# An encoder step on one core: the first head pair of tiles 3 to 5 is loaded where the block weights lay, from the middle of the row products

**Profiler page.** The page is one execution under the profiler, slowest core; times in us unless marked ns, Lnnn a source line. Parts: engine busy times, 40 slices in busy tenths (PEclk is TensorE's granted clock), DMA queues, the critical chain, the costliest instruction groups (busy, mean ns, idle before and its releaser), DMA issues.

```text
span 4369.4 us, 36478 instructions
## 1 busy us (share of the span) xinstructions
PE 3400.2 (78%) x11284; PEld 1990.7 (46%) x11284; DVE 3099.9 (71%) x6059; ACT 790.8 (18%) x1362; POOL 1825.7 (42%) x1558
## 2 busy tenths in 40 slices
PE   5766849878878397783898666898998989889880
PEld 2434445545446254452454455444444444444440
DVE  1143130156788888886689899788888888888896
ACT  1141020124113211232121244110000001101000
POOL 0000000045555566621223322566666666666674
PEclk8877979989999698895899777999999999999995
DMA  6201113288898899955777765999999999999996
GB/s 276 73 23 63 39 60 108 99 326 301 318 315 286 279 383 364 364 180 170 231 238 256 238 181 179 377 409 409 408 403 398 409 405 399 410 393 409 409 399 225
DMA packets 456964, 1224.53 MB, mean 280 GB/s; under 512 B 41189, under 2 KB 185973, under 8 KB 454717
## 3 DMA queue, kind: packets, MB, share of 16 engines
q0 software_dynamic: 221184, 805.40, 49.0%
q1 hardware_dynamic: 129040, 205.62, 13.5%
q10 hardware_dynamic: 106560, 211.35, 12.9%
HBM read 1159.89 MB, written 62.33 MB: 280 GB/s over the span
## 4 chain that ended last, share of the span: by engine, by line
DVE 26%; PE 22%; DMA 20%; issue 9%; POOL 4%; ACT 3%; SPq 1%; ACTq 0%; DVEq 0%; POOLq 0%
DMA expert_rows<-in_expert_u,expert_index 10%; PE ps_all L1960 10%; DVE expert_rows L2801 9%; POOL expert_rows L2570 4%; DMA expert_rows<-in_expert_v,expert_index 3%; DVE acc L2819 3%; PE ps_all L1159 2%; DVE keep L2232 2%; PE ps_all L1983 2%; DMA hT<-in_w_blk 2%; PE ps_all L1147 1%; PE ps_all L1409 1%; DMA x_rows<-side 1%; PE ps_all L1372 1%; DMA score_rows<-side 1%
## 5 line engine op out<-in xcount | busy, mean ns | idle before, releaser
L2570 POOL DMA_INDIRECT expert_rows<-in_expert_u,expert_index x768 | 891.4, 1161 | 1093.0 <-DVE acc L2819 407.4
L2570 POOL DMA_INDIRECT expert_rows<-in_expert_v,expert_index x768 | 922.8, 1202 | 816.1 <-DVE dots L2801 471.8
L2819 DVE SCALAR_TENSOR_TENSOR acc<-expert_rows,weights,acc 128x1024 f32<-128x1024 f32 x756 | 943.4, 1287 | 128.1 <-DMA expert_rows<-in_expert_v,expert_index 125.2
L2801 DVE CUSTOM_DVE_ANT_0 expert_rows<-expert_rows,h_rows_sb 128x1024 f32<-128x1024 f32 x768 | 916.5, 1221 | 75.3 <-DMA expert_rows<-in_expert_u,expert_index 66.8
L2279 PE MATMUL ps_all<-branchT,side 128*128 128x512 f32 x1536 | 732.3, 629 | 136.4 <-DVE side L2244 134.3
L2270 PE MATMUL ps_all<-hT,branchT 128*128 128x384 f32 x2048 | 682.6, 487 | 13.7 <-DMA branchT<-in_expert_uT 13.7
L1960 PE MATMUL ps_all<-hT,side 128*128 128x384 f32 x1600 | 551.5, 502 | 57.2 <-ACT hT L2041 18.5
L2279 PEld LDWEIGHTS ps_all<-branchT,side 128*128 128x128 f32 x1536 | 304.6, 202 | 525.3 <-issue 340.4
L2270 PEld LDWEIGHTS ps_all<-hT,branchT 128*128 128x128 f32 x2048 | 389.8, 190 | 312.3 <-issue 74.8
L1960 PEld LDWEIGHTS ps_all<-hT,side 128*128 128x128 f32 x1600 | 311.5, 196 | 279.1 <-ACT hT L2041 19.1
L2259 PE MATMUL ps_all<-keep 128*128 128x128 f32 x768 | 147.1, 361 | 82.8 <-DVE keep L2232 53.3
(11 more groups left out here) (384 smaller groups left out, 3831.9 us busy)
## 6 DMA issues: line engine op xcount, KB each, us to landing
branchT<-in_expert_uT ACTq DMA_DIRECT2D x128, 512.0 KB, 7.2
branchT<-in_expert_vj ACTq DMA_DIRECT2D x128, 512.0 KB, 9.7
side<-in_w_blk SPq DMA_DIRECT2D x60, 512.0 KB, 5.5
w_mod_ring<-in_w_mod SPq DMA_DIRECT2D x12, 2048.0 KB, 17.3
gate_rows<-branchT ACTq DMA_DIRECT2D x12, 2048.0 KB, 10.4
keep<-gate_rows ACTq DMA_DIRECT2D x32, 768.0 KB, 12.6
side<-in_w_oT SPq DMA_DIRECT2D x24, 512.0 KB, 4.3
side<-in_w_pqT SPq DMA_DIRECT2D x24, 512.0 KB, 5.9
```

What stands on the lines that cost most here:

```text
L2570: pool.indirect_dma_start(rows[:, r % ROWS, :], None, io[table], bass.IndirectOffsetOnAxis(ap=eidx[:, q % 3, k:k + 1], axis=0)).then_inc(r ...
L2801: dve.tensor_tensor_reduce(rows[:, r % ROWS, :], rows[:, r % ROWS, :], h2[:, :], 1.0, 0.0, ALU.mult, ALU.add, dot[:, j, k:k + 1]).then_inc ...
L2819: dve.scalar_tensor_tensor(own, rows[:, r % ROWS, :], wgt[:, j, k:k + 1], own, ALU.mult, ALU.add).then_inc(row_used, 1)
```

**Old kernel.**

- time, median of 3 runs: 4363.56 us
- profiled execution: its time, its span: 4371.27 us, 4369.4 us
- busy: PE, DVE, POOL, ACT: 3400.2, 3099.9, 1825.7, 790.8 us
- row products on PE (L1159, 592 ns each): 240, from 1153.3 us on
- pieces of the span: see below

**Computes.**

```python
h = rms_norm(x) * g_norm1 * (1.0 + sc1) + sh1
z = h @ w_in + b_in                      # queries, keys, values, gates of both branches
qa, ka = rms_norm(aq) * g_qa, rms_norm(ak) * g_ka
ha, hb, state = token_mix(...)           # A: 8 heads of 64, softmax over all earlier tokens;  B: mLSTM
merged = sigmoid(ga) * (ha @ w_pa) + sigmoid(gb) * (hb @ w_pb)
x = x + gt1 * (merged @ w_o)
h2 = rms_norm(x) * g_norm2 * (1.0 + sc2) + sh2
y = peer(h2)                             # per token and head: 16 of 16384 experts, rows of expert_u and expert_v
return x + gt2 * y
```

**Modification.** Slot 0 of tiles 3 to 5 moves to the front of `hT` and slot 1 to `branchT`; for tiles 6 and 7 the slots stay. SP loads slot 0 at the ninth row product, after the stores of the blocks and of the five rows of values (`sync_values`), not behind all stores. VectorE blanks slot 0 at the old place without the wait for row stores, and slot 1, with that wait, at the second attention beat. TensorE waits for 6 blanks before the first pair and for 12 before the second. The beat "projected" gets cost 0 instead of 6, which moves what follows against the gather units.

```diff
+    def sync_values(self, sp):
+        for j in range(2):
+            sp.wait_ge(self.blk_stored[j], self.BLOCKS // 2 * 16)
+            sp.wait_ge(self.row_stored[j], (self.TILES + 1 - j) // 2 * 16)
...
-        self.pair = (pair(branchT), pair(hT))
+        self.pair = (pair(branchT), pair(hT)) if earlier else (pair(hT), pair(branchT))
...
-    def vector_blank(self, dve):
-        for q, _, _ in self.pair:
-            for hh in range(2):
-                other = slice((1 - hh) * AD, (2 - hh) * AD)
-                for i in range(self.NL):
-                    dve.memset(self.slot(q, hh, i)[other], 0.0).then_inc(self.s.blanked, 1)
+    def vector_blank(self, dve, p):
+        q = self.pair[p][0]
+        for hh in range(2):
+            other = slice((1 - hh) * AD, (2 - hh) * AD)
+            for i in range(self.NL):
+                dve.memset(self.slot(q, hh, i)[other], 0.0).then_inc(self.s.blanked, 1)
...
-            if b == 0:
-                pe.wait_ge(self.s.blanked, self.past["blanked"] + 4 * self.NL)
+            if b in (0, self.U):
+                pe.wait_ge(self.s.blanked, self.past["blanked"] + (b // self.U + 1) * 2 * self.NL)
...
-    beats.append(("projected", 0, 6, 0, 0))
+    beats.append(("projected", 0, 0, 0, 0))
...
                 if kind == "row":
                     project.sync_row(sp, n)
+                    if n == 2 * Project.TILES - 2:
+                        project.sync_values(sp)
+                        later[0].sync_pair(sp, 0)
                 if kind == "projected":
                     project.sync_end(sp)
-                    later[0].sync_pair(sp, 0)
...
                         if c == 0:
                             dve.wait_ge(project.blk_psum, Project.BLOCKS)
-                            for j in range(2):
-                                dve.wait_ge(project.row_stored[j], (Project.ROWS + 1 - j) // 2 * 16)
...
-                        L.vector_blank(dve)
+                        L.vector_blank(dve, 0)
+                        if c:
+                            L.vector_blank(dve, 1)
+                        yield
+                    if kind == "attend" and c == 0 and n == 1:
+                        for j in range(2):
+                            dve.wait_ge(project.row_stored[j], (Project.ROWS + 1 - j) // 2 * 16)
+                        L.vector_blank(dve, 1)
                         yield
```

**Forecast.** TensorE's order of beats was taken to bound the kernel, from last row product through store and load to first scores. A start 14.7 us earlier, less 1.5 us for shifted beats, gave 13 us net: 4350.5 us, between 4337 and 4362.

**Effect.** Run time stayed within half a per cent, up by 0.36%.

The changed kernel takes 4380.89 us (median of 13 runs, 4366.65 to 4390.69), the kernel before 4363.56 us (13 runs, 4350.51 to 4372.47): ratio 1.0036, 95% interval 1.0025 to 1.0047. It is slower, by about 17 us.

The account below looks back on a forecast made before the run.

Parts of the forecast that it names:

- What bounds the kernel there, and what the stores cost: Ahead of the first scores TensorE's order of beats bounds; TensorE idles 18.84 us for the load, VectorE 5.84 for stores.
- The sum of the start, 14.7 us earlier: First scores start near 1260.6 us instead of 1275.3, with an addition, two weighted sums and six memsets left in front.
- The shifted beats fall at other places: In attention, VectorE busy 213.76 of 246 us, beats land elsewhere between dots and sums: 1.5 us taken off.
- The strongest way to the other side: VectorE's mLSTM steps set later behind the gather's sums; one more TensorE wait eats gain, about 4372 us; slower: chance 0.10.
- Slot 1 brings no new wait: At attention, slot 1 still waits for the stores, but TensorE needs it only six score groups later: no new wait.
- The clock, hoped to stay up for an idle time of some 4 us: Before the first scores, TensorE's clock may not fall to 0.58, which could give back a microsecond or two.

**Why the prediction was wrong.**

The forecast was 4350.5 us, 13 us faster; it came out at 4380.89 us, slower by a ratio of 1.0036. The main cause is the one-number edit that the prediction took for a detail: the cost of the beat "projected", 0 in place of 6. (A beat is a step of the work beside the gathers; VectorE takes beats between its dots and sums of expert rows, and the costs decide into which half of a gather unit a beat falls.) With the 6 back and all the rest of the change kept, the kernel took 4361.29 us (ratio to the kernel before 0.9995), 19.6 us less than the changed kernel; the kernel before with nothing but the 0 took 4388.84 us (1.0068).

- *What bounds the kernel there, and what the stores cost.* Right. TensorE stood 18.84 us for the stores and the load, and a start of attention that is earlier does reach the end. With the early load issued by ScalarE's queue and cost 6, the first scores came 108.2 us after the first row product, not 122.0 us, 13.8 us earlier, close to the 14.7 us of the forecast, and the kernel took 4348.81 us for 4362.73 us (0.9971). With the load taken apart over three row products and cost 6 the start came 11.0 us earlier, and the time was 4353.24 us (0.9978).
- *The sum of the start, 14.7 us earlier.* A step that failed: the loads were taken to be free once they were early. On SP's queue they lay in front of the row stores. The store of the ninth row went out behind them and freed its place 21.6 us after its issue; VectorE stood 10.61 us for it and TensorE 5.57 us for VectorE, so that 3.4 us (122.0 less 118.6) were left of 14.7. With the loads on ScalarE's queue no addition stood longer than 0.48 us for such a store.
- *"The shifted beats fall at other places", for which the prediction took off 1.5 us.* The failed step that turned the sign: this term was mis-sized by more than ten times. It cost 19.6 us with the load on SP's queue, 24.1 us with it on ScalarE's (4372.87 us for 4348.81 us). Two stages pay. At tiles 6 and 7 the first attention beats came into the half unit before, among VectorE's dots: it waited 24.55 us for scores that TensorE did not yet have, and did the dots and a choice of experts left over between the second and the third row maximum, 17.67 us apart, not 6.94 us. From the first scores to the last mLSTM product with the values it took 216.9 us for these tiles, not 201.1 us. All four kernels with these dots in between have the 17.7 us, all others 6.2 to 7.6 us. With VectorE's dots done first in this one half unit and the rest as early as ever, the kernel with ScalarE's load went from 4372.87 to 4356.32 us; with SP's load only from 4380.89 to 4373.36 us, where the intervals overlap. The wait itself does not lengthen this stretch: with ScalarE's load and cost 9 VectorE waited 28.86 us, dots done, the two maxima lay 6.19 us apart and the stretch was 205.0 us.
- The other stage is tiles 3 to 5: with these alone early, the kernel before took 4365.30 us (1.0015) and that with ScalarE's load 4352.39 us (0.9984, for 0.9971). Here a step of VectorE came late. TensorE's waits for the weighted keys of the mLSTM (L1588), 1260 to 1525 us, in the kernel with ScalarE's load and cost 6 (waiter, releaser, total us, times, longest):

```profile
PE ps_all L1458 <- DVE side L1588: 17.0, 7, 5.1
```

and with cost 0, with a wait of VectorE ahead of the step, for the rows of the gather's next tile:

```profile
PE ps_all L1458 <- DVE side L1588: 30.0, 9, 13.4
DVE expert_rows L2813 <- DMA h_rows_sb<-h_rows: 6.4, 1, 6.4
```

- The traces show why those rows are late. SP issues its loads in the order of the beats, and the loads of the third mLSTM head, for which it waits until the mLSTM is that far, moved ahead of the rows. SP's queue in the kernel before:

```profile
1408.29 0.77 SPq L2455 DMA_DIRECT2D h_rows_sb<-h_rows  x1
...
1422.98 0.32 SPq L1344 DMA_DIRECT2D side<-qk_b  x1
```

and in the changed kernel:

```profile
1421.70 0.33 SPq L1349 DMA_DIRECT2D side<-qk_b  x1
...
1423.82 0.42 SPq L2460 DMA_DIRECT2D h_rows_sb<-h_rows  x1
```

- All eight kernels with cost 0 for these tiles have this order and the wait (VectorE 2.4 to 6.4 us, then TensorE 8.4 to 13.4 us at once), none of the five with cost 6 (TensorE at most 5.1 us). From the last attention product to the last mLSTM product with the values it is 89.7 to 93.4 us in the eight, 86.7 to 87.7 us in the five. Up to the last product of the norm it is 329.1 to 332.3 us against 327.8 to 328.7 us, so the traces place 0.4 to 4.5 us there, of a price of 6 to 10 us. No run put this load back alone, and where the rest arises stays open. Later is not safer: with cost 9 the two stretches are 95.0 and 336.5 us, and the kernel took 4366.16 us, 17.4 us more than with cost 6.
- *The strongest way to the other side: mLSTM steps that come late behind the gather's sums.* It had the lever, the shift by 6 us of cost, and a time of 4372 us, with a chance of 0.10, and half of the mechanism. The wait that it read went from 54.1 to 52.2 us, but at tiles 3 to 5 a wait of its kind came up at another line, as said above, with a late load behind it. What it did not see is the loss at tiles 6 and 7, where beats came too early.
- *Slot 1 brings no new wait.* Right: with ScalarE's load VectorE's second six memsets, at 1277.13 us, had no idle time ahead of them.
- *The clock, hoped to stay up for an idle time of some 4 us.* Wrong, though small: after 5.04 us the first five microseconds of scores ran at 0.50 of full speed.

How the 0.41% of the cost splits over the two stages stays rough: the early place of tiles 6 and 7 was worth 0.10 to 0.57% in six pairs of kernels, that of tiles 3 to 5 0.13 to 0.22% in three.

**What to carry to other kernels.**

A load moved ahead in a queue is in front of everything behind it there: look what the next store or load in that queue releases, and put the load on another queue, or take it apart, before paying for it. Where engines interleave two streams by a list of costs, a cost that stands for a wait is part of the schedule: 6 us less there cost some 20 us and more, 3 us more cost 17 us, and the two edits have to be timed apart. An engine that reached a beat too early lost here not by the wait but by the work that it had not yet done and then had to put between the beats, and a queue that issued in the order of the beats held up a load behind one that was not yet due.

**What the runs showed of the hardware.**

Stores that stood behind loads in one DMA queue waited for them, on engines that another queue found free enough: VectorE stood 10.61 us for the store behind the loads on SP's queue, and at most 0.48 us for any store behind them with the loads on ScalarE's, at a DMA share of 0.90 in the row products of the latter and 0.89 in the kernel before. The Trainium skill, "DMA: Bandwidth & Descriptors", says under "Queues, rings and completion order" that every DMA engine takes turns between the queues it has work for, a packet at a time; the run agrees. The same page of the Trainium skill says under "Issuing engines are not separate DMA queues" that starting DMAs from several engines "will only save the time on the sequencer it takes to initiate the DMA"; here the measurement differs: SP issued the store only 0.64 us sooner after its addition (0.71 for 1.35 us), what was saved is the store's place in the line, and the whole kernel became 0.24% faster by the queue alone (0.9971 for 0.9995).

The granted clock fell to the lower level after a short idle stretch as after a long one here. Busy times by stretch (last columns: PE clock, DMA share, GB/s) of the kernel before, TensorE idle 18.84 us and then at work:

```profile
1257.00:1275.00 18.00, 0.00 (x0) 0.00 (x0) 6.59 (x17) 0.00 (x0) 5.88 (x6) 0.58 0.88 279
1275.00:1280.00 5.00, 4.74 (x7) 2.27 (x8) 0.52 (x1) 0.00 (x0) 0.00 (x0) 0.50 1.10 289
```

and of the kernel with ScalarE's load and cost 6, idle 5.04 us:

```profile
1259.00:1264.00 5.00, 0.13 (x1) 0.00 (x0) 4.83 (x11) 0.00 (x0) 4.10 (x3) 0.86 0.96 299
1264.00:1269.00 5.00, 4.83 (x8) 2.28 (x9) 2.79 (x4) 0.00 (x0) 4.37 (x3) 0.50 1.05 305
1269.00:1274.00 5.00, 4.31 (x24) 3.06 (x23) 5.00 (x6) 2.15 (x5) 3.63 (x3) 0.96 1.00 370
```

In both the first five microseconds of scores ran at 0.50 of full speed, 1.2 of 2.4 GHz, and the first pair of products took 2.05 us; the shorter wait gave nothing back of that. In the changed kernel, after 7.71 us idle, the five microseconds from 1274 us on had 0.59, and the first pair took 2.04 us.
